# Gathers that leave out the rows of a tile that hold no token

### What is the reference?

```python
SEQ, D_MODEL, EXPERT_FF = 512, 1024, 256

def hier_moe(h, w_rg, b_rg, w_re, b_re, w_gate, w_up, w_down):
    ...
    top_logits, top_idx = lax.top_k(e_in_group, TOP_K_IN_GROUP)      # two experts for each token
    top_w = jax.nn.softmax(top_logits, -1) * g_prob[..., None]
    expert_id = g_idx[..., None] * EXPERTS_PER_GROUP + top_idx
    gates = ...
    y = jnp.zeros_like(h)
    for e in range(N_EXPERTS):                                        # 16; the second block has 32
        hid = jax.nn.silu(h @ w_gate[e]) * (h @ w_up[e])
        y = y + gates[..., e:e + 1] * (hid @ w_down[e])
    return y
```

### Which lines change?

Slots without a token now get the index 1024, past the last row (511): the table `tok` holds the token number less 1024, and the last step of the routing adds 1024 to what the matmul gave. The gathers have a bound of 511 and leave out what is past it. So that the buffers never hold what was never written, DVE clears both `xg` at the start of each expert stage, and GpSimd waits for this ahead of its first gather. Nothing else is changed; the store of the results and the last gather handle the same rows as before.

```diff
+NO_TOKEN = 1024
...
-    c["tok"] = k[:, None] + P * np.arange(TT)[None, :]
+    c["tok"] = k[:, None] + P * np.arange(TT)[None, :] - NO_TOKEN
...
-                step(dve.tensor_copy(k.tok_of[:], tbank[0:S, 0:NT]))
+                step(dve.tensor_scalar(k.tok_of[:], tbank[0:S, 0:NT], float(NO_TOKEN), None, ALU.add))
...  in experts, and the same in experts_moving:
+        blank = k.sem(f"{name}_blank")
...
                 pool.wait_ge(k.rows_stored, 16 * TT)
+                pool.wait_ge(blank, 2)
...
                     pool.indirect_dma_start(xg[b % 2][:], None, rows, bass.IndirectOffsetOnAxis(
-                        ap=idx[b % 2][:], axis=0)).then_inc(x_in[b % 2], 16)
+                        ap=idx[b % 2][:], axis=0), bounds_check=SEQ - 1, oob_is_err=False).then_inc(x_in[b % 2], 16)
...
+                for x in xg:
+                    dve.memset(x[:], 0.0).then_inc(blank, 1)
                 copy_x(0, 0)
                 every_tile(dve, used, tile)
```

### What did one profiled run look like?

One profiled execution on the slowest core, in us unless ns is written; L12 is line 12 of the kernel. 1 busy time (PEld: TensorE's weight loads), 2 busy tenths in 40 slices (PEclk: granted clock), 3 DMA queues, 4 the chain that ended last, 5 costly groups with the idle time before them and its releaser, 6 DMA issues. The chain is left out here.

```text
span 1638.4 us, 20917 instructions
## 1 busy us (share of the span) xinstructions
PE 1334.7 (81%) x7738; PEld 1067.4 (65%) x7748; DVE 735.3 (45%) x1316; ACT 437.2 (27%) x941; POOL 367.4 (22%) x336
## 2 busy tenths in 40 slices
PE   7976679985999707989999989999898749887782
PEld 5765546775999607868988978778677625444441
DVE  2678678354444365663652636682123431111102
ACT  3241113312233214443242242423313201111110
POOL 5321200401011013302404324044335011111102
PEclk9998689986999958999999999999999869989987
DMA  4232040028999242400211203322130599999996
GB/s 185 77 138 101 0 150 6 29 76 306 376 376 378 84 153 72 155 1 6 103 65 65 103 27 103 105 77 78 44 121 22 227 361 351 379 383 381 383 388 236
DMA packets 67259, 273.19 MB, mean 167 GB/s; under 512 B 6240, under 2 KB 16096, under 8 KB 54368
## 3 DMA queue, kind: packets, MB, share of 16 engines
q1 hardware_dynamic: 53600, 234.25, 38.9%
q0 software_dynamic: 6656, 23.07, 4.4%
q10 hardware_dynamic: 6912, 14.69, 2.6%
HBM read 242.56 MB, written 29.43 MB: 166 GB/s over the span
## 5 line engine op out<-in xcount | busy, mean ns | idle before, releaser
L1453 POOL TENSOR_TENSOR block_w_lo<-block_w,block_w_hi 128x512 fp32r<-128x512 f32 x128 | 171.7, 1350 | 399.9 <-ACT block_w_hi L1439 399.9
L2099 PE MATMUL e_gu<-e_w,e_xT 128*64 128x256 f32 x1024 | 137.4, 428 | 46.9 <-DMA e_w<-in_gu 46.2
L2099 PEld LDWEIGHTS e_gu<-e_w,e_xT 128*64 128x64 f32 x1024 | 88.6, 154 | 86.6 <-issue 58.6
L1439 ACT ACTIVATE block_w_hi<-block_w 128x512 fp32r<-128x512 f32 x128 | 78.5, 628 | 223.6 <-PE dil_bank L231 109.6
L229 PE MATMUL dil_bank<-block_w_hi,xT_hi 128*128 128x512 f32 x288 | 119.0, 413 | 10.3 <-POOL block_w_lo L1453 10.3
L230 PE MATMUL dil_bank<-block_w_lo,xT_hi 128*128 128x512 f32 x288 | 116.6, 405 | 0.0
L231 PE MATMUL dil_bank<-block_w_hi,xT_lo 128*128 128x512 f32 x288 | 116.5, 404 | 0.0
L2169 DVE TENSOR_TENSOR e_prod<-e_sg,e_gu 128x128 f32<-128x128 f32 x32 | 9.2, 288 | 184.2 <-ACT e_sg L2213 184.2
L229 PEld LDWEIGHTS dil_bank<-block_w_hi,xT_hi 128*128 128x128 f32 x288 | 78.3, 272 | 15.4 <-POOL block_w_lo L1453 10.8
L230 PEld LDWEIGHTS dil_bank<-block_w_lo,xT_hi 128*128 128x128 f32 x288 | 78.5, 273 | 4.6
L231 PEld LDWEIGHTS dil_bank<-block_w_hi,xT_lo 128*128 128x128 f32 x288 | 78.2, 272 | 4.8
(11 more groups left out here) (453 smaller groups left out, 3035.4 us busy)
## 6 DMA issues: line engine op xcount, KB each, us to landing
e_w<-in_gu SPq DMA_DIRECT2D x48, 2048.0 KB, 17.0
e_w<-in_dn SPq DMA_DIRECT2D x48, 1024.0 KB, 25.8
block_w<-in_w_dil SPq DMA_DIRECT2D x9, 2048.0 KB, 8.0
block_w<-in_w_out SPq DMA_DIRECT2D x4, 2048.0 KB, 9.0
block_w<-in_w_gates SPq DMA_DIRECT2D x4, 2048.0 KB, 11.0
slot_rows<-e_y ACTq DMA_DIRECT2D x64, 128.0 KB
w_t<-in_w_in_t SPq DMA_DIRECT2D x15, 512.0 KB, 3.6
slot_rows<-blank SPq DMA_DIRECT2D x12, 512.0 KB, 5.8
```

The costliest lines, as they stand in the source:

```text
L1439: act.activation(wh[:, j % RING, 0:width[i]], k.w[:, slot, c, 0:width[i]], ACT.Copy).then_inc(hi_ready, 1)
L1453: pool.tensor_tensor(wl[:, j % RING, 0:width[i]], k.w[:, (q0 + i) % 2, c, 0:width[i]], wh[:, j % RING, 0:width[i]].bitcast(F32), ALU.subtr ...
L2099: ins = pe.matmul(gubank[b % 2][g * S:(g + 1) * S, 0:2 * FG], xT[b % 2][:, c * S:(c + 1) * S], w1[b][:, w:w + 2 * FG], start=(c == 0), sto ...
```

### What were the times without the change?

| | us |
|---|---|
| median of three runs | 1641.45 (1640.94 to 1642.62) |
| the profiled execution | 1640.31 |
| its span | 1638.4 |
| first gather of the first expert stage issued | 386.0 |
| first gather of the second expert stage issued | 1328.7 |
| PE busy over the span | 1334.7 |
| DMA issues of `e_xg` | 48 (16 and 32 tiles) |

### Did it help?

Change in run time: -1.1%.

The changed kernel took 1624.26 us (1620.46 to 1626.76, four runs) against 1641.2 us on the same chip: a ratio of 0.9893, 95% interval 0.9867 to 0.9918, so 1.1% faster, by 13 to 22 us. The direction and the place were right; the gain, 16.9 us, is about twice the forecast one of 9 us.

A forecast was written before the change was run, and what follows sets the result against it. The prediction took the first expert stage as bound by gapless PE with DMA also full, the second by full DMA engines. Saved bytes and added clears gave 1641.45 - 11 + 1.5 + 0.5 = 1632.5 us, range 1626 to 1644.

The forecast's parts named there:

- Where the change acts: Both expert stages: bytes are worth time in the second only, where PE waits 44.8 us for weights; 512 first-stage rows bring nothing.
- DMA engines full from 400 to 560 us: First expert stage: PE busy without a gap at full clock while the DMA engines are full too.
- What the bytes are worth: Second expert stage: leaving out 1024 rows, 4.19 MB, saves 13.1 us by queue share or 10.8 at 390 GB/s; 11 taken.
- The clears: DVE clears two buffers ahead of each stage's first gather, up to 2.3 us; counted 1.5 us in the first, 0.5 second.
- The rival: Gathers: contiguous blocks leave the first DMA engines fully loaded, weights end with them, only clears remain: 1644 us; no separate chance.

### Why was the prediction wrong by half, and where it was right?

**The cause.** The gain lies in the second expert stage, where the DMA engines are full with weights. Half of its gathered bytes (4.19 of 8.39 MB) are gone, and that was worth 20.8 us there: five kernels with all the bytes took 274.7 us on average from the routing's end to the last product with `w1`, and three with half of them 253.9 us. With the change in the second stage alone the whole kernel took 1624.16 us against 1644.24, a ratio of 0.9869 (0.9849 to 0.9890); with the change in both stages it took 1624.26 against 1641.2, a ratio of 0.9893 (0.9867 to 0.9918).

**Where the change acts: right.** The prediction said that bytes have a price in the second stage only, since in the first PE has no gap. With the change in the second stage alone the kernel was no slower than with both: leaving out 512 more rows in the first stage added nothing that can be seen. In the second the wait of PE for weights fell from 46.2 to 29.9 us. The prediction called the DMA engines full from 400 to 560 us in the first stage; their share was 1.01 to 1.02 up to 520 us and 0.50 from there. The conclusion doesn't need it, as PE has no gap in all of that time.

**What the bytes are worth: the step that failed.** The forecast took 4.19 MB at the rate of a full window (390 GB/s, 10.8 us) or at the gathers' own packet time (13.1 us), and settled on 11 us. The term measured 20.8 us. Both prices count only the time in which the rows themselves occupy the engines. They leave out that the weights' packets, loaded beside them, get longer: with the rows halved the mean 16 KB packet fell from 687 to 659 ns and the 8 KB one from 341 to 326. With all engines full in both kernels, 373 GB/s flowed before and 394 after. An average rate of a mixed stream is not the price of one part of it. An estimate from the packets gives the shares: 1024 rows at 159 ns, what a row takes unhindered, are 10 us on 16 engines; the rows' own longer packets add 4 us (2048 at 211.4 ns and 1024 at 194.5 ns are 14.6 us apart); and the weights' packets, some 3800 of each size shorter by 28 and 15 ns, add 10 us. The sum is above the 20.8 us measured, so it gives the sizes only roughly, but the forecast had nothing at all for the last term. The window taken was also the quickest of the four from 1340 to 1560 us; but at its mean of 373 GB/s the bytes would have come to 11.2 us, so this was not the error.

The Trainium skill says in "DMA: Bandwidth & Descriptors", section "Anatomy of one DMA — SWDGE (gpsimd) path", that data move at 436 GB/s; by that figure 4.19 MB would be 9.6 us, an estimate, and the measurement, 20.8 us, decides.

**Why a row makes its neighbours slower** was narrowed down, not settled. It is not, in the main, that empty slots all read row 0: with different rows in them the kernel took 1643.08 us against 1644.24, and with every slot on row 0 it took 1641.39. It is not the indirect gather: with ordinary loads of the same size it took 1642.9 us against 1644.53. It goes with the bytes or with the 4 KB packets: with every row still loaded but half as wide it took 1618.49 us against 1644.53. Bytes and packets were halved together there. And it may belong to GpSimd's own queue, through which all these rows came; no run loaded them through another. The packets show the meeting itself. From 1334 to 1549 us before the change, a 16 KB packet of the weights took 621 ns on average when no packet of a row overlapped it in time, and 789 ns when some did; with the ordinary loads in place of the gathers it was 620 and 770 ns. Packets of the stores, which go the other way, did nothing of the kind: 613 ns with stores alone under way. The Trainium skill, same page, "Queues, rings and completion order", says that each engine takes turns between its queues packet by packet and drains a whole packet before it switches. Turns of that kind would put packets one behind the other and not lengthen them, and the traces agree that little time is counted twice: the packets' durations add up to 1.01 to 1.02 of the engines' time in the windows before. The longer packets are lost time. What loses it is not shown; the traces do not say which engine a packet ran on.

**The clears: right that they matter little.** The forecast took 1.5 us in the first stage and 0.5 in the second. Alone they moved the time by a ratio of 1.0003 (0.9987 to 1.0020), so from -2 to +3 us. They do hold up the first tile of the first stage by 2.4 us. In the second stage the length didn't grow (275.4 against 276.2 us): the first gather, issued 2.4 us later, landed 3.8 us after its issue in place of 7.1, as the weights queued ahead of it moved meanwhile (their packets end some 6 us behind the routing's end with and without the clears).

**The rival.** The strongest way to a slower kernel was that rows are dealt to the engines in blocks, so that empty rows at the end of a tile relieve some engines only, and weights still end with the others: 1644 us. The time was 1624.26 us. Dropping whole rows at the end of a tile and halving all rows evenly gave the same length of stage, 253.8 and 252.9 us. So rows left out at the end of a tile free as much as half of each row does. How the rows are dealt to the engines no run shows.

### What carries over to other kernels?

Where the DMA engines are full, price a small stream by what the stage does without it, not by its bytes over the average rate: here loads in 4 KB packets from GpSimd's queue, beside 8 KB and 16 KB packets of weights, cost 5.0 us a MB, while the rate of 390 GB/s gave 2.6. In a stage where PE has no gap the same saving is worth nothing, so look at both stages before building it for both. Slots without work are best not loaded where the DMA engines are full; a clear of the buffer ahead of the first load is nearly free where queued transfers fill the wait.

### What did the runs show of the hardware?

A row left out by the bound remains as a packet of 4 bytes that takes some 10 ns, and the count of packets doesn't change (6656 in the gathers' queue before and after). The page's line of HBM traffic shows 242.56 MB in both kernels, as if these rows had been read, while the queues' bytes fell by 6.28 MB, so the queue table is the one to read. With the rows half as wide the same line did fall, by 4.20 MB.

```profile
HBM read 242.56 MB, written 29.43 MB: 168 GB/s over the span
...
HBM read 238.36 MB, written 29.43 MB: 165 GB/s over the span
```

The bound makes the issue of a gather on GpSimd slightly longer, 965 ns where it was 930 for 64 rows, off the path here:

```profile
L2079 POOL DMA_INDIRECT e_xg<-token_rows,e_idx x32: 961/965/1017, 1336.1 to 1567.8; - x32
```

64 reads of one and the same 4 KB row in a gather take hardly longer than reads of different rows: 213 ns a packet against 207 with different rows in the empty slots.
